# Stick-breaking attention: every other step of the second pass issued in reverse, exps released by halves

### What is the reference?

```python
z = jnp.einsum('bhqd,bhkd->bhqk', qb, k, preferred_element_type=jnp.float32) * scale
visible = (kpos[None, :] < qp[:, None]) & key_ok[None, :]
log_1m = jnp.where(visible, jax.nn.log_sigmoid(-z), 0.0)
later = lax.cumsum(log_1m, axis=3, reverse=True) - log_1m
w = jnp.where(visible, jnp.exp(jax.nn.log_sigmoid(z) + later), 0.0)
return jnp.einsum('bhqk,bhkd->bhqd', w.astype(v.dtype), v,
                  preferred_element_type=jnp.float32)
```

### What was edited?

A step of the second pass is `back` when it is whole (all 256 queries), not on the diagonal, not the first of its batch, and its predecessor isn't `back`. A `back` step waits for both halves of the exps two steps back, then issues its carried sums (which now start the banks), both triangle products and the scores. `arg_rdy`, on which ScalarE waits, counts two for each step: in a `back` step after each half of the scores, in another step after the second and the fourth carried-sum matmul. ScalarE waits for it ahead of each half. The other waits on `arg_rdy` are doubled.

```diff
+        for b, bt in enumerate(batches):
+            back = False
+            for i in range(bt["n"]):
+                stp = steps[bt["s0"] + i]
+                whole = not stp["half"] and stp["diag"] is None and i > 0
+                back = whole and not back
+                stp["back"] = back
...
-            def scores(s, z, x):
+            def scores(s, z, x, first=True):
...
-                                       rhs=QT[rh * 64:(rh + 1) * 64, pp, q0 + lo:q0 + 256], start=(pq == 0), stop=True, skip_group_check=True)
+                                       rhs=QT[rh * 64:(rh + 1) * 64, pp, q0 + lo:q0 + 256], start=(first and pq == 0), stop=True, skip_group_check=True)
...
-                                   rhs=cols(CS[32 * g:32 * g + 32, stp["i"], :], 1, part), start=False, stop=True,
+                                   rhs=cols(CS[32 * g:32 * g + 32, stp["i"], :], 1, part), start=stp["back"], stop=True,
                                    tile_position=(32 * g, 0), skip_group_check=True)
-                return ins
+                    if g % 2 == 1 and not stp["back"]:
+                        ins.then_inc(arg_rdy, 1)
...
+                    if steps[s]["back"]:
+                        if i > 1:
+                            e.wait_ge(w_rdy, 2 * (s - 2) + 2)
+                        carry(s)
+                        tri(s, 0)
+                        tri(s, 1)
+                        scores(s, z, 0, first=False).then_inc(arg_rdy, 1)
+                        scores(s, z, 1, first=False).then_inc(arg_rdy, 1)
+                        continue
                     scores(s, z, 0)
...
-                    if i > 0:
-                        tri(s, 0)
-                    ins = tri(s, 1)
                     if s in cs_no:
-                        ins = carry(s)
-                    ins.then_inc(arg_rdy, 1)
+                        if i > 0:
+                            tri(s, 0)
+                        tri(s, 1)
+                        carry(s)
+                    else:
+
+                        tri(s, 1).then_inc(arg_rdy, 2)
...
-                    e.wait_ge(arg_rdy, s + 1)
                     for x in range(2):
+                        e.wait_ge(arg_rdy, 2 * s + x + 1)
```

More of the change, by code:

```diff
@@ L760, in load_k @@
                 if c >= NK:
-                    e.wait_ge(arg_rdy, chunks[c - NK]["end"])
+                    e.wait_ge(arg_rdy, 2 * chunks[c - NK]["end"])
                 e.dma_start(out=KT[:, slot, :].rearrange("p (g t) -> p g t", g=4)[:, :, 0:ch["m"] * 128],
@@ L948, in sums @@
                 if not bt["first"]:
-                    e.wait_ge(arg_rdy, s0)
+                    e.wait_ge(arg_rdy, 2 * s0)
                     e.wait_ge(base_rdy, base_no[b - 1])
```

### Where does the old version spend its time?

One profiled execution on the slowest core, in us unless ns is written; L12 is line 12 of the kernel. 1 busy time (PEld: TensorE's weight loads), 2 busy tenths in 40 slices (PEclk: granted clock), 3 DMA queues, 4 the chain that ended last, 5 costly groups with the idle time before them and its releaser, 6 DMA issues. The chain is left out here.

```text
span 2037.1 us, 37508 instructions; the slowest of 8 cores (2014.3 to 2037.1 us)
## 1 busy us (share of the span) xinstructions
PE 1735.8 (85%) x13916; PEld 733.1 (36%) x14064; DVE 559.5 (27%) x822; ACT 1393.9 (68%) x1673; POOL 240.3 (12%) x325
## 2 busy tenths in 40 slices
PE   1899999988996888998898988998989889892587
PEld 1344444423442333343333333333333333332243
DVE  2456666551100113022112021211211312111354
ACT  1456656433332899999999999999999999990000
POOL 0222232312331000000000000000000000000553
PEclk9999999988998798999898899999999999996799
DMA  6754455233443312132113121311311313115982
GB/s 168 220 173 144 135 179 155 70 98 114 149 149 94 119 56 63 56 111 86 55 48 97 32 92 46 93 57 62 99 45 56 101 34 93 40 32 179 300 289 87
DMA packets 160620, 217.80 MB, mean 107 GB/s; under 512 B 12768, under 2 KB 120800, under 8 KB 160320
## 3 DMA queue, kind: packets, MB, share of 16 engines
q1 hardware_dynamic: 142432, 168.18, 27.8%
q0 software_dynamic: 13104, 35.93, 5.0%
q10 hardware_dynamic: 4912, 11.30, 1.5%
HBM read 171.07 MB, written 44.30 MB: 106 GB/s over the span
## 5 line engine op out<-in xcount | busy, mean ns | idle before, releaser
L1004 ACT ACTIVATE b_LW<-b_Z 128x1024 bf16<-128x1024 f32 (+1 forms) x592 | 532.6, 999 | 38.3 <-PE b_Z L811 20.8
L811 PE MATMUL b_Z<-b_QT,b_KT 64*128 64x256 bf16 (+1 forms) x4736 | 444.5, 278 | 133.3 <-ACT b_LW L1004 76.2
L1011 ACT ACTIVATE b_LW<-b_Z 128x1024 bf16<-128x1024 f32 (+1 forms) x592 | 533.8, 975 | 32.4 <-PE b_Z L860 18.2
L811 PEld LDWEIGHTS b_Z<-b_QT,b_KT 64*128 64x128 bf16 x4736 | 159.5, 95 | 385.2 <-issue 370.1
L849 PE MATMUL b_Z<-b_LW,b_cb 128*128 128x512 bf16 (+1 forms) x1102 | 284.2, 370 | 8.5 <-issue 5.4
L960 DVE CAST b_CS<-b_Z 128x512 bf16<-128x512 f32 (+1 forms) x147 | 93.1, 633 | 500.7 <-PE b_Z L840 500.7
L69 PE MATMUL ps<-xwo,wt 128*128 128x512 bf16 x877 | 202.7, 389 | 17.7 <-ACT fo L646 10.2
L880 PE MATMUL b_Z<-b_LW,b_V 128*64 128x256 bf16 (+1 forms) x2368 | 191.4, 292 | 3.4 <-ACT b_LW L1011 2.4
L796 POOL DMA_DIRECT2D oa_d<-b_oo x8 | 6.0, 752 | 1202.5 <-DVE b_oo L984 952.4
L962 DVE TENSOR_TENSOR b_CS<-b_Z,b_base 128x512 bf16<-128x512 f32 x134 | 92.7, 692 | 200.5 <-PE b_Z L840 200.5
L880 PEld LDWEIGHTS b_Z<-b_LW,b_V 128*64 128x64 bf16 x2368 | 113.4, 117 | 70.9 <-issue 68.5
(11 more groups left out here) (86 smaller groups left out, 1223.9 us busy)
## 6 DMA issues: line engine op xcount, KB each, us to landing
b_KT<-kt_d SPq DMA_DIRECT2D x69, 512.0 KB, 4.7
b_V<-v_d SPq DMA_DIRECT2D x69, 512.0 KB, 3.7
xs<-hT SPq DMA_DIRECT2D x15, 2048.0 KB, 13.8
wst<-w_in SPq DMA_DIRECT2D x42, 512.0 KB, 5.7
v_d<-vo POOLq DMA_DIRECT2D x65, 128.0 KB, 3.2
kt_d<-kto POOLq DMA_DIRECT2D x64, 128.0 KB, 2.0
g_d<-fo POOLq DMA_DIRECT2D x64, 128.0 KB, 2.1
f_gg<-g_d SPq DMA_DIRECT2D x4, 2048.0 KB, 16.1
```

Of the source, the lines that this page charges most:

```text
L811: ins = e.matmul(z[:, c0 + lo:c0 + 256], lhsT=KT[rh * 64:(rh + 1) * 64, slot, pp * 512 + j * 128:pp * 512 + (j + 1) * 128], rhs=QT[rh * 64 ...
L1004: e.activation(out=cols(LW[:, s % RS, x * 1024:(x + 1) * 1024], 2, half), in_=cols(first_pass_bank(x), 2, half), func=AF.Softplus).then_in ...
L1011: e.activation(out=cols(LW[:, s % RS, x * 1024:(x + 1) * 1024], 2, half), in_=cols(second_pass_banks(s)[:, x * 1024:(x + 1) * 1024], 2, ha ...
```

### How long did it take before?

| | before |
|---|---|
| median of 3 runs | 2041.02 us (2033.99 to 2094.29) |
| the profiled execution's own time | 2038.91 us |
| its span on the profiled core | 2037.1 us (2014.3 to 2037.1 over the cores) |
| PE busy | 1735.8 us (85%) |
| ACT busy | 1393.9 us (68%) |
| DVE busy | 559.5 us (27%) |
| exps, line 1011 | 592 instructions, 533.8 us, first at 677.5, last at 1834.7 us |
| softplus, line 1004 | 592 instructions, 532.6 us |
| scores, line 811 | 4736 matmuls, 444.5 us |
| triangle, line 849 | 284.2 us |
| carried sums, line 860 | 1152 matmuls, 110.2 us |
| 800 to 1000 us: PE, ACT busy, granted clock | 183.86, 185.05 us, 0.93 |
| 1400 to 1600 us: PE, ACT busy, granted clock | 176.33, 190.70 us, 0.94 |

### Faster or slower?

The kernel needs nearly the same time, 0.46% more.

The changed kernel takes 2045.72 us (median of 6 runs) against 2035.28 us for the kernel before (6 runs beside them). The ratio is 1.0046, with a 95% interval of 1.0029 to 1.0062: the change costs about 9 us.

The account below looks back on a forecast made before the run. The prediction took ScalarE's exps to set the pace, with TensorE hardly faster. From 2041 us it took 5 us of waits on the sums and 7 us of exp period, giving 2029 us, range 2004 to 2048.

Parts of the forecast that it names:

- ScalarE as the pace setter: Second pass, whole steps: ScalarE sets the pace, 42 exps in 40.80 us, 0.971 us each or 1.943 us a step.
- stays inside the slack: Backward step waiting for both halves before anything: adds to TensorE's 31.2 us wait for exps, but costs no time.
- 0.10 us a step: Steady whole steps: TensorE's sums, scores and triangle take 1.84 us together, leaving only about 0.10 us of slack a step.
- 0.1 us a step for fewer changes of the kind of matmul: TensorE: four changes in two steps instead of six, at 0.1 us each; not on ScalarE's path in steady stretches.
- 5 us from the waits on the sums: Exps' waits on the sums, 18.2 us over 30 waits, mostly where half steps become whole: early release wins 5 us.
- 7 us from a shorter exp period: Some 550 exps: period a third of the way from 0.971 to 0.931 us, 0.013 us each, 7 us.
- strongest way to the other side: Some 250 backward steps: no head start, ScalarE waits 0.1 us each at low clock, 25 us, 2066 us; over 2% slower 0.04.

### Why was the prediction wrong?

The main cause: the change made the kernel slower by 0.46% (2045.72 against 2035.28 us) because TensorE, in a backward step, stands still until both exp halves two steps back are over, and then first goes through a second wait, for carried sums that were ready long before. That second wait comes 0.106 us after the first, and lies on the ring exp, TensorE, exp that sets the pace of the second passes: an exp must be over before TensorE may fill its banks again, and the exp two steps on waits for that. With that wait alone moved ahead of the waits for the exps, the second passes fell from 573.4 to 560.0 us on core 0 (562.9 before the change) and the kernel came out at 0.9968 of the time before. Put into a kernel with no backward step, in the same place, the satisfied wait lengthened the second passes from 560.4 to 570.6 us.

Over two steps the account is: 0.106 us for the second wait, 0.126 us for more matmul work between the restart and the matmul that releases the exp (1.423 against 1.297 us), less 0.135 us from that matmul to the exp (0.371 against 0.506 us; the releasing matmul is now a score of 256 columns with a row of 0.269 us, where it was a sum of 512 columns with one of 0.384). That is 0.097 us for each of about 122 pairs, 11.8 us as an estimate; 10.5 us were measured in the second passes of core 0 and 11.3 us in the mean over the cores.

Point by point:

- The prediction took ScalarE as the pace setter at 0.971 us an exp. Wrong. An exp can follow another after 0.920 us. The 0.971 was the mean of 0.920 three times and 1.126 once: the ring held ScalarE in every second step already, without an idle time that the views print.
- It saw that a backward step waits for both halves before anything, and said that this "stays inside the slack". This is the step that failed, in two ways. First, there was no slack: its 0.10 us a step was the difference between TensorE's own work (1.84 us) and the step time (1.943 us), which is throughput, while the ring was already as long as two steps (3.886 us). When the kernel before was given only this late wait in every other step, forward order kept, its second passes rose from 562.9 to 585.5 us and the ratio was 1.0084. Second, the sum had no term for the wait for the carried sums, which the new order puts right behind the late one: that term is the loss. With it out of the way the late start itself was covered by the release in halves, and the second passes took 560.0 us against 560.4 with the half release alone.
- It gave TensorE 0.1 us a step for fewer changes of the kind of matmul. The price of a change was estimated well: scores follow the last triangle product after 0.312 us, where triangle products follow each other after 0.216 us. The saving is real between scores: two neighbouring groups with the change to the triangle take 0.98 us where two separate ones took 2 x 0.55. Between the carried sums nothing merged, as the wait falls between them and TensorE idles 0.34 us there. And TensorE's work didn't set the pace: the order with the second wait out of the way had 560.0 us in the second passes, plain forward order with the half release 560.4.
- It took 5 us from the waits on the sums where a batch goes from half to whole steps. Most of it stayed: 1.29 us in the pass that was looked at, 16.8 us in all against 18.2 on core 0, with 3.5 us of new waits for the scores.
- It took 7 us from a shorter exp period over 550 exps. The period became longer, by 10.5 us over the second passes. Only the half release worked as hoped, for 2.5 us by itself.
- Its strongest way to the other side, that a backward step begins nothing until the exp is whole, named the right place with the wrong size and without the second wait: it had the late start cost 0.1 us in each of 250 backward steps, in stretches of low granted clock. There are 127 backward steps, about 0.097 us went for each two steps, and it went at a granted clock of 1.00 in the pass that was looked at.
- Its range (2004 to 2048 us) held the time, its direction did not. The forecast of 2029 us was 12 us below the 2041 us from which it started; measured beside each other, the change added about 9 us. That the time lay within the range owes nothing to the mechanism: the gains of 5 and 7 us did not come.

What stays open: the ratios and the sums of the second passes differ by some microseconds, and always to the same side. Against the kernel before, the late wait in forward order added 22.6 us in the second passes and 17 us by the ratio; the added satisfied wait 7.7 and 2 us; both exp halves released at the end of a backward step 34.8 and 27 us; and the half release alone, 2.5 us shorter there, gained 4 us by the ratio. In these four kernels the mean granted clock over the cores was 0.940 to 0.942, where the kernel before beside them had 0.938 to 0.939; whether that is the reason was not followed further. So the size of a gain or loss is read here from the second passes, and the ratios show only the whole kernel's time.

### What carries over to other kernels?

Two engines that hand buffers back and forth form a ring, and its latency, not either engine's throughput, may set the pace; read it by start-to-start distances against the smallest distance seen, since the printed busy and idle times hid 0.206 us in every second step here. A wait that is already satisfied cost nothing here while the engine had earlier work in flight, and 0.106 us each time where it had none: put it ahead of the wait on which the engine really stands, not behind. When an order of work is reversed, look at what its first instruction needs, as all the rest moves behind that.

### What did the runs show of the hardware?

- A satisfied wait right behind one on which TensorE's queue stood cost 0.106 us (restart 1.269 against 1.163 us after the exp's start), and about 0.11 us again in forward order (1.268 to 1.275 against 1.161 to 1.163 us).
- Exps of 128x1024 float32 from PSUM have rows of 1.018 to 1.024 us but follow each other after 0.920 us, at times 0.903 us; a semaphore wait between the halves added nothing to that (0.920 us with and without it).
- A change of the kind of matmul took about 0.1 us (0.312 us from the last triangle product to the scores, 0.216 us between triangle products), and two carried sums held TensorE as long as four, 0.32 us. So with the sums of a backward step in two parts, two steps took 3.88 us without a gap. The changed kernel's TensorE worked about 3.57 us in two steps: 3.98 us less the 0.42 us by which its second group of sums began later than 0.32 us after the first (1229.47 to 1230.21).
- The matmuls ran in the order in which they were written in every stretch that was read. The Trainium skill (TensorE: Matmul & The Clock Gate, The mechanism, under what overlaps and what doesn't) says that matmuls keep program order in start and end, while weight loads overlap matmuls in flight only where their row group differs. The traces agree as far as they go: the sums' weight load at 1230.177 us came after the second wait, and 0.031 us later the first matmul.
